# Filler products taken out of the two chunk-inversion stages of a three-block model

### What does this kernel compute?

```python
# first block: one step per token; state s is 64x64 per head, 4 heads
def step(s, inp):
    r_t, w_t, k_t, v_t, a_t, b_t = inp
    sa = jnp.einsum('bhvk,bhk->bhv', s, a_t)
    s = (s * w_t[:, :, None, :] + sa[..., None] * b_t[:, :, None, :]
         + v_t[..., None] * k_t[:, :, None, :])
    return s, jnp.einsum('bhvk,bhk->bhv', s, r_t)
# third block: gated delta rule, by chunks, 8 heads
lmat = jnp.where(strict, jnp.einsum('bhncd,bhnsd->bhncs', kb, k) * decay, 0.0)
rhs = jnp.concatenate([vb, kb * jnp.exp(gc)[..., None]], axis=-1)
sol = lax.linalg.triangular_solve(lmat + eye, rhs, left_side=True, lower=True, unit_diagonal=True)
```

### Which lines change?

All four calls of `warm` in the two stages go: 4 and 5 fillers in the first block, 11 and 2 in the third. Nothing else changes, and the other calls of `warm` in the kernel stay.

```diff
--- rwkv_chunk_stage (first block), program of TensorE
-                warm(K, 0, 4)
                 for q in range(PAIRS):
                     pe.wait_ge(b_ready, 2 * (q + 1))
                     products(q, 0, a_t, b_blocks)
...
-                warm(K, 0, 5)
                 pe.wait_ge(placed, 1)
                 for lot in range(LOTS):
                     pe.wait_ge(w_out, 2 * (lot // 2 + 1))
--- gdn_chunk_stage (third block), program of TensorE
                     last.then_inc(taken, 1)
-                warm(K, 7, 11)
                 pe.wait_ge(turning_in, 2)
                 for j in range(BASE):
                     b, r = divmod(j, 4)
...
                 last.then_inc(turned_back, 1)
-                warm(K, 0, 2)
                 run(step, result)
```

### What does the profiler show before the change?

The page is one execution under the profiler, slowest core; times in us unless marked ns, Lnnn a source line. Parts: engine busy times, 40 slices in busy tenths (PEclk is TensorE's granted clock), DMA queues, the critical chain, the costliest instruction groups (busy, mean ns, idle before and its releaser), DMA issues. The chain is left out here.

```text
span 2673.7 us, 40514 instructions
## 1 busy us (share of the span) xinstructions
PE 2572.9 (96%) x15806; PEld 2198.4 (82%) x15806; DVE 1536.9 (57%) x2384; ACT 1010.6 (38%) x1703; POOL 601.1 (22%) x478
## 2 busy tenths in 40 slices
PE   8999999999999999999999999998899999999998
PEld 6768877888888777867888888995678999999987
DVE  5875667476653466865533335985534446666733
ACT  4365343442222433354423323645543333322223
POOL 3343111121100123452100001355642101211101
PEclk9999899999999999999999999999899999999999
DMA  4200321123323342212323222220000222232231
GB/s 164 93 20 3 110 95 63 60 91 100 98 95 100 126 117 83 96 50 70 96 96 101 95 95 96 72 87 9 3 2 25 87 80 95 80 95 88 95 96 62
DMA packets 62698, 213.10 MB, mean 80 GB/s; under 512 B 8726, under 2 KB 9582, under 8 KB 62390
## 3 DMA queue, kind: packets, MB, share of 16 engines
q1 hardware_dynamic: 61334, 210.00, 24.2%
q10 hardware_dynamic: 1184, 0.59, 0.1%
HBM read 205.17 MB, written 2.10 MB: 78 GB/s over the span
## 5 line engine op out<-in xcount | busy, mean ns | idle before, releaser
L308 PE MATMUL ps<-normed,slab_parts 128*128 128x512 f32 (+3 forms) x2168 | 746.6, 344 | 18.2 <-DVE normed L676 10.2
L158 ACT ACTIVATE slab_parts<-ring 128x1024 fp32r<-128x1024 f32 x372 | 393.1, 1057 | 957.3 <-PE ps L310 926.2
L310 PE MATMUL ps<-normed,slab_parts 128*128 128x512 f32 (+3 forms) x2168 | 729.1, 336 | 0.0
L309 PE MATMUL ps<-normed,slab_parts 128*128 128x512 f32 (+3 forms) x2168 | 728.8, 336 | 0.0
L162 DVE TENSOR_TENSOR slab_parts<-ring,slab_parts 128x1024 fp32r<-128x1024 f32 x356 | 475.6, 1337 | 378.8 <-ACT slab_parts L158 377.9
L308 PEld LDWEIGHTS ps<-normed,slab_parts 128*128 128x128 f32 x2168 | 411.2, 190 | 66.2 <-issue 19.2
L309 PEld LDWEIGHTS ps<-normed,slab_parts 128*128 128x128 f32 x2168 | 411.0, 190 | 43.7 <-issue 3.1
L310 PEld LDWEIGHTS ps<-normed,slab_parts 128*128 128x128 f32 x2168 | 410.2, 189 | 42.4
L308 PE MATMUL ps<-hidden,slab_parts 128*128 128x512 f32 x544 | 211.6, 389 | 0.0
L309 PE MATMUL ps<-hidden,slab_parts 128*128 128x512 f32 x544 | 211.6, 389 | 0.0
L310 PE MATMUL ps<-hidden,slab_parts 128*128 128x512 f32 x544 | 211.6, 389 | 0.0
(11 more groups left out here) (651 smaller groups left out, 4132.3 us busy)
## 6 DMA issues: line engine op xcount, KB each, us to landing
ring<-in_stream SPq DMA_DIRECT2D x376, 512.0 KB, 3.7
h<-in_x SPq DMA_DIRECT2D x8, 256.0 KB, 6.4
mix_y<-in_sgu_b SPq DMA_DIRECT2D x1, 1024.0 KB, 7.0
xn<-index_q SPq DMA_DIRECT2D x16, 64.0 KB, 2.1
xn<-dsa_k SPq DMA_DIRECT2D x16, 64.0 KB, 2.0
xn<-dsa_q SPq DMA_DIRECT2D x16, 64.0 KB, 2.0
out_features<-ffn_hidden SPq DMA_DIRECT2D x2, 512.0 KB, 2.7
xn<-in_c_recip_count SPq DMA_DIRECT2D x1, 512.0 KB, 3.2
```

What stands on the lines that cost most here:

```text
L158: self.nc.scalar.activation(self.hi[:, n % PARTS, :], self.ring[:, n % SLOTS, :], ACT.Copy).then_inc(self.hi_ready, 1)
L308: nc.tensor.matmul(to, lhsT[0], rhs[0], start=start, stop=False)
L309: nc.tensor.matmul(to, lhsT[0], rhs[1], start=False, stop=False)
L310: return nc.tensor.matmul(to, lhsT[1], rhs[0], start=False, stop=stop)
```

### How fast was the old version?

| | |
|---|---|
| time, median of 3 executions (lowest to highest) | 2679.24 us (2671.61 to 2679.75) |
| the profiled execution | 2675.04 us, its span 2673.7 us |
| TensorE products busy | 2572.9 us, 96% of the span |
| VectorE, ScalarE, GpSimd busy | 57%, 38%, 22% |
| mean granted clock of TensorE | 0.982 |
| the stage of the first block, place in the span | about 212 to 260 us |
| the stage of the third block, place in the span | about 1920 to 2026 us |

### What happened to the run time?

The kernel now needs 0.64% more time.

The changed kernel took 2693.56 us (median of 6 executions, 2688.74 to 2696.6) beside 2676.6 us for the kernel before (6 executions). The ratio is 1.0064, with a 95% interval of 1.0044 to 1.0084, that is +17 us (12 to 22). Timed once more beside the kernel before it was 1.0056 (1.0036 to 1.0075), +15 us. The change makes the kernel slower by 0.6%, clear of the noise. The profiled execution took 2691.29 us, its span is 2690.0 us, and TensorE's mean granted clock is 0.971 where it was 0.982.

A forecast was written before the change was run, and what follows sets the result against it. TensorE, busy 96% of the span, was taken to set the end nearly everywhere. Terms +2.5, +3, +1.7 and +3.5 us, less 1 us returned, gave +9.7 us: 2689 us, range 2679 to 2702; chance of slower 0.55.

The forecast's parts named there:

- The fillers' own time is off the path: First and third blocks: deleted fillers run inside TensorE's waits for VectorE or ScalarE; only about 1 us is returned.
- The first group of the first block: First block, 3.71 us of products after the first fillers: without them about two thirds more, +2.5 us.
- The second group of the first block: First block, nearly 5 us between the second fillers and the row at 245.84: somewhat over half more, +3 us.
- The step: After a standstill TensorE comes back at 1.2 GHz, where products take twice their time, until real products have raised the clock.
- turning transposes: Third block, transposes behind the wait: their 1.74 us double without the fillers, +1.7 us.
- the first levels: Third block, first levels of the inversion: they start slowly at the low clock, estimated +3.5 us.
- way to a loss past 20 us: Third block's stage: small products may leave the clock low for much of it, and the loss grows past 20 us.
- The way to a time that is not slower: Clock stays 2.4 GHz after first block's waits, returns within third's first transposes: 2678 us; chance within 0.3% 0.41.

### Why was the prediction right in its mechanism and low in its size?

The main cause of the measured +15 to +17 us is TensorE's granted clock. Without the fillers it is at 0.50 (1.2 GHz instead of 2.4 GHz) when the inverted blocks arrive, and the products of the chunk inversion, which keep TensorE busy from there on, run at half rate until the clock is back. In the first of two profiles of the changed kernel TensorE ran at 0.50 from the second wait of the first block, at 240.7 us, to about 297.5 us, against about 255.5 to 289.5 us before; from that wait to the first product of the scan behind the stage it took 38.96 us for 28.79. In the third block the transposes behind the wait took 3.22 us for 1.74, the clock was back some 14 us after they began, and from them to the first product of the scan it took 80.75 us for 75.75. These two distances make up 15.2 of the 16.3 us by which the two spans differ. Over the whole span, 12 executions of the changed kernel had mean granted clocks of 0.967 to 0.974 and 63 executions of the kernel before 0.976 to 0.984; within the kernel before, too, the slowest execution with a clock on record, 2684.48 us, had 0.976 and the fastest, 2665.75 us, had 0.983.

**The fillers' own time is off the path.** The prediction said that the deleted products (3.67, 4.56, 11.08 and 1.90 us) stand inside waits and that only about 1 us of them delays anything. That was right in the main: without them TensorE stands still for 3.56, 2.04 and 12.14 us at the three long waits (3.57, 3.71 and 12.13 us in the second profile), and the waits end with ScalarE's or VectorE's work. What was returned is nearer to 1.7 us: without the first group the first products started 1.1 us earlier, and without the second group the joins started 0.6 us earlier.

**The first group of the first block, predicted +2.5 us, measured +0.5 us.** The prediction let the 3.71 us of products behind it take two thirds more. With this group alone left out they took 5.37 us, +1.7 us, but they started 1.1 us earlier. In the first profile of the whole change they took 6.42 us. The term was too large, since the clock came back sooner than assumed in four of the five profiles without this group (5.14 to 5.37 us).

**The second group of the first block, predicted +3 us, measured +3.3 us where the clock came back and about 10 us where it did not.** The step was that real products raise the clock after a few us, so that only the nearly 5 us of joins behind the group are stretched. With this group alone left out they did: the joins went from 1.06 us for four transposes to 0.61 us about 5 us after the wait, and the stage lost 3.3 us. In the first profile of the changed kernel the same products kept 0.50 to the end of the stage, and from the wait to the scan 10.2 us were lost; in the second profile it was 4.0 us. The scan itself lost nothing (19.8 us to its fourth chunk, 20.3 us before), since the kernel before runs it at 0.50 too. So the mechanism was right, and the term was sized for one of two outcomes. With the second group alone put back into the changed kernel the stage lost 0.3 us, and the kernel stood 5.4 us (2 to 8) over the kernel before, against 15 to 17 us without it.

**The third block, predicted +1.7 us for the turning transposes and +3.5 us for the first levels.** The transposes lost 1.5 us. From the transposes to the first product of the scan it took 5.0 to 5.1 us more in all five profiles without these fillers, so the two terms were right as to the stage. The scan, which the sum put at nothing, took 32.4 us in three of these profiles (33.0 us before) and 36.6 and 36.7 us in the other two, where it ran at 0.50 for about 20 us rather than about 10. In the five profiles with these fillers it took 31.4 to 33.0 us; whether the longer scan belongs to the change or is chance is not shown. By time the two groups of the third block were worth 6.4 us (2 to 10).

**The sum**, 9.7 us, is low against +17 us (12 to 22) and +15 us (10 to 20). The missing part is that the clock, once low, may stay low beyond the products at which the estimates ended: in the first block to the end of the stage, 10.2 us in one profile for the 3 us of the sum, and in the third block, in two of five profiles, for longer in the scan, about 4 us that the sum did not have. The prediction had such a stay as its way to a loss past 20 us, but put it into the third block's stage, where the clock was back after some 14 us in each profile. The predicted range of 2679 to 2702 us held the time. The way to a time that is not slower, with the clock unharmed by the short waits of the first block, did not come about: the clock fell there in every profile without the second group.

**Is it the standstill?** The rival explanation is that TensorE loses by standing still. With the second group replaced by 64 products of 32x32 that kept it busy through the whole wait, the clock fell all the same (1.00 in the stretch from 235 to 240 us, 0.57 in the next 10 us), and the kernel took 10 us (5 to 14) more, of which up to 2 us is that the small products ended late. It is the clock that the large fillers keep, not the engine's readiness.

The Trainium skill, page "TensorE: Matmul & The Clock Gate", section "What's actually happening", says that the slow clock is the default, that activity releases it, and that how long a start stays slow varies from run to run of the same kernel. This case's traces agree: the clock was 0.50 at the end of the 12.14 us of standstill, it rose from 0.50 to 0.84 in the mean of a stretch while the eleven fillers of the third block ran, and two profiles of the changed kernel have the same products at 0.50 to the end of the stage in one and at 1.00 after 7 to 8 us in the other. Its table puts the clock at full rate after a short time of sustained work; here the measurement differs, if the busy time of the profile is taken for that work, for in the changed kernel TensorE was busy for 9.29, 10.00 and 10.00 us of three successive stretches of 10 us and the clock stayed at 0.50.

**What stays open.** Timed alone, both first-block groups out cost 1.6 us (-2 to +6) and the third block's 6.4 us (2 to 10), together about 8 us; the whole change costs 15 to 17 us. Added up with their noise the parts give about 2 to 14 us, which overlaps with 10 to 20 and 12 to 22. The clocks of the same executions agree better: on average the granted clock was lower by 0.0024 with both first-block groups out, by 0.0055 with the third block's out, together 0.0079, and by 0.0098 in the second series of the whole change. Whether the rest is chance in when the clock comes back, or the removals work on each other, is not settled by these runs; nor is why the second group was worth 5 us (1 to 9) when it was taken out of the kernel before and about 10 us when it was put back into the changed one. That the clock is the cause does not hang on it.

### What carries over to other kernels?

Price a filler by the granted clock of what comes behind it, not by its own busy time: here 22 fillers, 21 us of deleted products, hid inside waits but for some 1.7 us and were worth 15 to 17 us. Follow the low clock to the place where it really comes back, also beyond the products right behind the wait, and give the estimate two outcomes if that place differs between profiles. Five products of 128x128 by 512 columns kept the clock through a wait of some 4 us; 64 products of 32x32 by 32 columns filled the same wait, and the kernel took 10 us (5 to 14) more.

### What did the runs show of the hardware that was not expected?

- A busy TensorE can stay at 1.2 GHz for long: the products of the joins and of the scan ran at 0.50 from 240.7 to about 297.5 us in the first profile of the changed kernel, and the clock rose only some 3 us into the 256-column products of the weight stream. In three other profiles without the fillers ahead of the joins it rose within the 128x64 joins, 5 to 8 us after they began.
- The clock can fall while TensorE is busy: it did so behind 128 instructions of 32x32 back to back (4.23 us), and TensorE had been busy without a break from 225 us on (12.00 us of the 12 us ahead of them).
- One wait of 2.46 us that no filler covers, in the first block at about 223 us, was followed by half clock in three of ten profiles (5.37, 5.21 and 5.26 us for 32 products) and by full clock in seven (3.71 us). The instructions around that wait are the same in all ten, so the same wait meets either outcome; that this is part of why executions of one kernel differ by 14 to 19 us is likely but not shown.
